# Routed experts: half of down's contraction in high and low fp32r parts, the other half left in fp32

### Which function is being tuned?

```python
def one_block(args):                      # rows of one expert
    rows, gates, e = args
    xb = x_pad[rows]                      # 128 x 1024
    h = jax.nn.silu(xb @ w_gate[e]) * (xb @ w_up[e])      # 128 x 256
    return (h @ w_down[e]) * gates[:, None]               # 128 x 1024
...
y = layer_norm(DN_ALPHA * h1 + (shared + routed))
```

### What was edited?

The first of down's two chunks is split like gate and up: ScalarE copies it and the first chunk of the transposed hidden to fp32r, VectorE subtracts for the low parts, and TensorE adds three fp32r products in place of one fp32 product for each half of the outputs. The second chunk stays as it was. Each of the four new parts has one buffer. To make room, the third down buffer moves into the space of `lru`, and `hidden` and `hidden_t` get buffers of their own.

```diff
-        self.last_down = self.sbuf(ctx, "last_down", FC * D)
...
-                     ((self.wide, RAW * W_GU), (self.wide, RAW * W_GU + FC * D), (self.last_down, 0))]
+                     ((self.wide, RAW * W_GU), (self.wide, RAW * W_GU + FC * D), (self.lru, 2 * D))]
...
-        act_g, hidden = (carve(mem.zt, D * ROWS + FF * i, FF) for i in range(2))
-        hidden_t = carve(mem.zt, D * ROWS + 2 * FF, FC, P)
+        act_g = carve(mem.zt, D * ROWS + DC * P, FF)
+        hidden, hidden_t = take("hidden", FF), take("hidden_t", FC, P)
+        d_hi, d_lo = take("down_hi", D, dt=F32R), take("down_lo", D, dt=F32R)
+        h_hi, h_lo = take("hidden_hi", P, dt=F32R), take("hidden_lo", P, dt=F32R)
...
             def down(b):
                 pe.wait_ge(s_hdr, b + 1)
-                pe.wait_ge(s_dn_w[b % RAW], 16 * (b // RAW + 1))
+                pe.wait_ge(s_dlo, b + 1)
                 for n, (read, done) in enumerate(((s_y0, s_dn0), (s_y1, s_dn1))):
                     if b:
                         pe.wait_ge(read, b)
-                    for c in range(FC):
-                        last = nc.tensor.matmul(mem.bank[4 + n][:, :], hidden_t[:, c, :],
-                                                w_dn[b % RAW][:, c, 512 * n:512 * n + 512],
-                                                start=(c == 0), stop=(c == FC - 1))
-                    last.then_inc(done, 1)
+                    at, out = slice(512 * n, 512 * n + 512), mem.bank[4 + n][:, :]
+                    nc.tensor.matmul(out, h_hi, d_hi[:, at], start=True, stop=False)
+                    nc.tensor.matmul(out, h_hi, d_lo[:, at], start=False, stop=False)
+                    nc.tensor.matmul(out, h_lo, d_hi[:, at], start=False, stop=False)
+                    nc.tensor.matmul(out, hidden_t[:, 1, :], w_dn[b % RAW][:, 1, at], start=False, stop=True)\
+                        .then_inc(done, 1)
...
+            def split_down(b):
+                act.wait_ge(s_dn_w[b % RAW], 16 * (b // RAW + 1))
+                if b:
+                    act.wait_ge(s_dn1, b)
+                nc.scalar.activation(d_hi, w_dn[b % RAW][:, 0, :], ACT.Copy).then_inc(s_dhi, 1)
...
                 split(b + 2, 0)
                 if b:
                     write_y(b - 1)
+                split_down(b)
+                act.wait_ge(s_hdt, b + 1)
+                nc.scalar.activation(h_hi, mem.bank[6][:, 0:P], ACT.Copy).then_inc(s_hhi, 1)
                 split(b + 2, 1)
...
                 split(b + 2, 0)
                 if b:
                     write_y(b - 1)
-                dve.wait_ge(s_hdt, b + 1)
+                dve.wait_ge(s_hhi, b + 1)
                 if b:
                     dve.wait_ge(s_dn1, b)
-                nc.vector.tensor_copy(hidden_t, mem.bank[6][:, 0:FC * P].rearrange("p (c i) -> p c i", c=FC))\
-                    .then_inc(s_hdr, 1)
+                nc.vector.tensor_tensor(h_lo, mem.bank[6][:, 0:P], h_hi, ALU.subtract)
+                nc.vector.tensor_copy(hidden_t[:, 1, :], mem.bank[6][:, P:2 * P]).then_inc(s_hdr, 1)
+                dve.wait_ge(s_dhi, b + 1)
+                nc.vector.tensor_tensor(d_lo, w_dn[b % RAW][:, 0, :], d_hi, ALU.subtract).then_inc(s_dlo, 1)
                 split(b + 2, 1)
```

More of the change, by code:

```diff
@@ L1543, in expert_stage @@
         rows = [carve(mem.zt, D * i, D) for i in range(ROWS)]
-        act_g, hidden = (carve(mem.zt, D * ROWS + FF * i, FF) for i in range(2))
-        hidden_t = carve(mem.zt, D * ROWS + 2 * FF, FC, P)
+        act_g = carve(mem.zt, D * ROWS + DC * P, FF)
+        hidden, hidden_t = take("hidden", FF), take("hidden_t", FC, P)
+        d_hi, d_lo = take("down_hi", D, dt=F32R), take("down_lo", D, dt=F32R)
+        h_hi, h_lo = take("hidden_hi", P, dt=F32R), take("hidden_lo", P, dt=F32R)
         y = [carve(mem.lru, D * i, D) for i in range(2)]
-        x_t = carve(mem.lru, 2 * D, DC, P)
+        x_t = carve(mem.zt, D * ROWS, DC, P)
         extra_ids = ctx.enter_context(nc.sbuf_tensor("extra_ids", [P, 4], U32))
@@ L1560, in expert_stage @@
                                           sem("hidden_transposed"), sem("hidden_t_ready"))
+        s_dhi, s_dlo, s_hhi = sem("down_hi_ready"), sem("down_lo_ready"), sem("hidden_hi_ready")
         s_dn0, s_dn1, s_y0, s_y1 = sem("down_left_ready"), sem("down_right_ready"), sem("y_left_ready"), sem("y_right_ready")
```

### Where does the old version spend its time?

How to read it: one execution, slowest core, us unless ns; L and a number is a source line. 1 busy time by engine, 2 the same in 40 slices (tenths; PEclk the granted TensorE clock), 3 DMA queues, 4 the chain that set the end, 5 groups by cost and what they waited for, 6 DMA issues and landing times. The chain is left out here.

```text
span 1693.3 us, 21070 instructions
## 1 busy us (share of the span) xinstructions
PE 1514.3 (89%) x8028; PEld 1146.0 (68%) x8028; DVE 1037.6 (61%) x1663; ACT 597.7 (35%) x855; POOL 468.2 (28%) x298
## 2 busy tenths in 40 slices
PE   7999689989899898799994599999999999999764
PEld 7999689988898886344431477677766777666421
DVE  4815998605665664144446576777777767776367
ACT  2356323322302311000000455555555555555301
POOL 2333554422142231000115233332221121232124
PEclk8999789988999996799997799999999999999986
DMA  5221112210000000711024599999999999999293
GB/s 184 88 72 66 50 62 87 87 40 1 2 1 1 1 1 13 314 53 38 29 116 152 189 367 369 372 366 376 368 366 366 365 366 360 364 364 355 99 412 119
DMA packets 53158, 313.21 MB, mean 185 GB/s; under 512 B 14928, under 2 KB 15952, under 8 KB 34320
## 3 DMA queue, kind: packets, MB, share of 16 engines
q1 hardware_dynamic: 33312, 276.16, 42.7%
q0 software_dynamic: 19760, 35.89, 5.7%
HBM read 301.33 MB, written 42.12 MB: 203 GB/s over the span
## 5 line engine op out<-in xcount | busy, mean ns | idle before, releaser
L1816 DVE TENSOR_TENSOR gate_up_lo<-wide,gate_up_hi 128x2048 fp32r<-128x2048 f32 x128 | 293.0, 2290 | 112.4 <-ACT gate_up_hi L1759 111.4
L326 PE MATMUL bank<-x_hi,w_hi 128*128 128x274 f32 x768 | 231.8, 302 | 31.0 <-POOL w_lo L288 22.2
L1759 ACT ACTIVATE gate_up_hi<-wide 128x2048 fp32r<-128x2048 f32 x128 | 244.4, 1912 | 35.6 <-PEq L1188 35.6
L328 PE MATMUL bank<-x_hi,w_lo 128*128 128x274 f32 x768 | 229.1, 298 | 0.0
L327 PE MATMUL bank<-x_lo,w_hi 128*128 128x274 f32 x768 | 228.5, 298 | 0.0
L1687 PE MATMUL bank<-gate_up_hi,rows_hi 128*128 128x512 f32 x512 | 206.4, 403 | 2.7 <-DVE rows_lo L1825 2.7
L1689 PE MATMUL bank<-gate_up_hi,rows_lo 128*128 128x512 f32 x512 | 201.1, 393 | 0.0
L1688 PE MATMUL bank<-gate_up_lo,rows_hi 128*128 128x512 f32 x512 | 200.2, 391 | 0.0
L1624 POOL DMA_INDIRECT expert_rows<-lru,slot_ids x64 | 93.0, 1453 | 331.5 <-DVE lru L1832 331.5
L326 PEld LDWEIGHTS bank<-x_hi,w_hi 128*128 128x128 f32 x768 | 151.6, 197 | 33.1 <-POOL w_lo L288 29.2
L288 POOL TENSOR_TENSOR w_lo<-w_raw,w_hi 128x1024 fp32r<-128x1024 f32 x48 | 119.3, 2487 | 190.0 <-ACT w_hi L389 190.0
(11 more groups left out here) (279 smaller groups left out, 2449.0 us busy)
## 6 DMA issues: line engine op xcount, KB each, us to landing
wide<-in_w_exp SPq DMA_DIRECT2D x64, 2048.0 KB
wide<-in_w_exp SPq DMA_DIRECT2D x43, 1024.0 KB
w_raw<-in_w_in SPq DMA_DIRECT2D x48, 512.0 KB, 3.3
last_down<-in_w_exp SPq DMA_DIRECT2D x21, 1024.0 KB
expert_rows<-expert_rows SPq DMA_DIRECT2D x8, 2048.0 KB, 13.0
wide<-in_w_out SPq DMA_DIRECT2D x1, 3584.0 KB, 20.8
wide<-in_w_out SPq DMA_DIRECT2D x1, 2560.0 KB, 12.7
zt<-in_x_t SPq DMA_DIRECT2D x2, 1096.0 KB, 7.0
```

The costliest lines, as they stand in the source:

```text
L326: nc.tensor.matmul(out, wh[:, k, :], x_hi[:, k, at], start=(k == 0), stop=False)
L328: last = nc.tensor.matmul(out, wl[:, k, :], x_hi[:, k, at], start=False, stop=(k == DC - 1))
L1759: nc.scalar.activation(half(w_hi[b % 2], u), half(w_gu[b % RAW], u), ACT.Copy).then_inc(s_whi, 1)
L1816: nc.vector.tensor_tensor(half(w_lo[b % 2], u), half(w_gu[b % RAW], u), half(w_hi[b % 2], u), ALU.subtract).then_inc(s_wlo, 1)
```

### How long did it take before?

| | |
|---|---|
| median of 3 runs | 1697.23 us (1694.03 to 1698.07) |
| the profiled execution | 1695.11 us, span 1693.3 us |
| TensorE matmul busy | 1514.3 us (89%) |
| VectorE busy | 1037.6 us (61%) |
| ScalarE busy | 597.7 us (35%) |
| GpSimd busy | 468.2 us (28%) |
| DMA | 313.21 MB, mean 185 GB/s |

### What was predicted before the run?

TensorE was taken to pace the expert stage at 10.02 us per expert; 18 to 22 us saved over 64 experts, about half of it eaten, gave 1686 us, 8 in 10 between 1670 and 1722.

### Faster or slower?

The kernel now needs 0.66% more time.

The changed kernel took 1705.05 us (median of 5 runs, 1704.51 to 1710.09) where the kernel before took 1696.35 us (5 runs, 1692.14 to 1698.07). The ratio is 1.0066, 95% interval 1.0046 to 1.0087: slower by 0.7%, where I had forecast faster.

A forecast was written before the change was run, and what follows sets the result against it.

The forecast's parts named there:

- the term of TensorE: Down on TensorE: six split and two fp32 products save 0.28 to 0.35 us per expert, 18 to 22 us in all.
- the load of ScalarE and VectorE: Expert stage: high parts add about 1.0 and 0.2 us on ScalarE; VectorE goes from 7.3 to 8.7 of 9.7 us.
- the step from the DMA share to the pace: Expert stage: faster pace needs 380 GB/s from engines 97% busy at 368 GB/s; about half the gain expected eaten.
- the DMA term: Expert stage: more DMA traffic and the new in-order work were expected to eat about half of the 18 to 22 us.
- the loss was taken as a share of the gain: Expert stage: the loss was put at about half of TensorE's 18 to 22 us gain.
- the strongest way to a slower kernel: Down waits for its late low part, or VectorE's cycle exceeds the old period: about 1722 us; slower by over 0.3%: 0.28.
- My 0.4 us per expert: Expert stage, slower case: 0.4 us more per expert would give about 1722 us.

### Why was the prediction wrong?

I had forecast 1686 us, 0.6% faster, because TensorE set the pace of the experts, the change takes 18 to 22 us of work from it, and busier DMA engines would eat about half of that. The kernel became 0.7% slower.

**The main cause.** The change makes TensorE ask for an expert every 9.68 us, in a kernel whose DMA engines bring one in about 10.0 us over a long stretch. The transfers queue up (a 1 MB load lands after 16.1 us early and 21.2 us late in the stage), the scatters of y, on the same DMA engines, land late, and with only two y buffers ScalarE stands up to 4.5 us before its y write, with down's new parts and the second split of gate and up behind it. VectorE, which follows ScalarE, is late with the low rows (the low part of the gathered token rows), and TensorE waits for them before up. The stage then runs at 10.44 us per expert, slower than DMA would need. Five runs show it. With 0.5 MB less loaded per expert, of about 3.7 MB (380 GB/s x 9.68 us), the changed kernel ran at 9.68 us to the end and took 0.9913 of the time of before (0.9879 to 0.9947). With a third y buffer the changed kernel ran at 9.68 us and then at 10.02 us, waited for weights and not for landings, and took 0.9971 (0.9954 to 0.9987). With all the new work on ScalarE and VectorE but TensorE's products as before, it took 1.0002 (0.9981 to 1.0022) without any wait for a landing. And the third y buffer in the kernel before gave 1.0008 (0.9984 to 1.0032), the smaller load in the kernel before 0.9996 (0.9971 to 1.0020), so neither is a gain by itself.

**Right: the term of TensorE.** I put down's four fp32 products at 3.43 us, two of them and six split products at 3.15 us or a little less, and the saving at 0.28 to 0.35 us per expert, 18 to 22 us in all. Undisturbed it was 10.01 - 9.68 = 0.33 us, or 21 us in 64 experts. In the traces an fp32r product of 128 x 512 is issued every 0.23 us, an fp32 one every 0.86 us, so three for one save a fifth of the time.

**Right: the load of ScalarE and VectorE.** I put VectorE at 8.7 us of 9.7 us. While nothing waited for a landing it was 34.85 us in 40 us, or 8.4 us in 9.68 us, and it fits: down's low part took 1.22 us for my 1.15 us, the high part 1.05 us for 1.0 us.

**Wrong: the step from the DMA share to the pace.** I worked out that a faster TensorE needs 380 GB/s where the engines moved 368 GB/s at 97% busy, and took it that this would eat half of the gain. The engines did move 380 GB/s, but only for the first part of the stage: 9.69 us per expert for 21 intervals, then 10.44 us for 38. The long-run rate is that of the run with the third y buffer, 364 to 368 GB/s and 10.02 us per expert, which is also the pace of the kernel before. TensorE and DMA were nearly level there, though only TensorE showed as the pacing engine. So the DMA term is not half of the gain but nearly all of it once the transfers have queued up: with the third buffer the gain is what is won before that, in the profiled runs 601.83 - 592.37 = 9.5 us between the first and the last load of down, and not 21 us. The Trainium skill (DMA: Bandwidth & Descriptors, Where 436 GB/s comes from) says that about 358 GB/s per core at the HBM side binds transfers between HBM and SBUF. The runs here are a little above it, 364 to 368 GB/s in the long run and 380 GB/s for 150 us, and these decide.

**Wrong: the loss was taken as a share of the gain.** I let DMA take about half of a gain of 18 to 22 us, so the sum could not come out slower. A limit by DMA alone would have left the kernel no slower than before, at 10.01 us. That it went to 10.44 us comes from a second step, which had no term in my sum: a landing of about 19 us with two y buffers holds the y write to one in about 10.4 us, and in-order work behind that wait is late with it. While ScalarE waits, the weight buffers are given back later, and the DMA engines carry less: 350 GB/s at a share of 0.93. Putting the y write behind down's parts, so that less waits with it, brought the ratio from 1.0066 to 1.0020 (0.9999 to 1.0041) with the wait itself left in place. I had named the start of this path as the strongest way to a slower kernel, at 0.28 for slower in all: down's low part comes late behind the landing and down waits for it. The start was right, the end was not: late in the stage down's wait for its low part is 0.12 us per expert, and 0.61 us is up's wait for the low rows, which VectorE makes behind the second split. My 0.4 us per expert meets the measured 10.44 - 10.03 = 0.41 us by luck: the prediction gives no working for it, and it holds for 38 experts only, after 21 that gained.

In the trace before, the sign was there: ScalarE waited 128.6 us in 47 of 64 y writes for a landing, although next to nothing was lost by it. I read it as a price and not as the sign of a queue that is nearly full. The Trainium skill (DMA: Bandwidth & Descriptors, Queues, rings and completion order) says that a DMA engine goes round its queues packet by packet. No run here shows the order of packets; that the scatters, on a queue of their own, landed late under more weight traffic, and in time with 0.5 MB per expert less, is compatible with it. The counts are too: from 1000 to 1160 us the loads of weights made 4660 packets and the gathers and scatters 4659, with 51.01 and 9.33 MB, so in strict turns the small ones would get on only as fast as the large ones.

**What stays open.** The waits for landings in the kernel before are in its profiled run (117.7 us from 1000 to 1550 us) but not in the run with all the new work and fp32 products, which has the same pace and moves as much. At 367 GB/s from 1320 to 1540 us that run had a scatter land a median 11.6 us after its issue, where with the third y buffer, at 367 GB/s as well, ScalarE waited for weights. So about 367 GB/s is full in one execution and not in another, and no run here explains that. Nor was it tried whether a fourth buffer for the weights would hold 9.68 us longer. The equality of the two limits at 10.01 us also is only measured, not derived.

### What carries over to other kernels?

When one engine is busy all the time and the DMA engines are at 97% with it, count both as the limit, and find what each is able to do alone (one run with fewer bytes shows it) before pricing a saving on one of them. A gain that lasted for some 20 of 64 equal steps and then turned was here the mark of transfers queueing up; compare the step time early and late, not the mean alone. Before adding in-order work behind a wait for a landing, see how long that wait already is, and give its buffer one more copy or put the work ahead of it.

### What did the runs show of the hardware that I had not expected?

- With the third y buffer the DMA engines moved 379 GB/s at a busy share of 0.97 from 1000 to 1160 us, and then only 367 GB/s at 0.95 from 1320 to 1540 us, with the same mix of 2 MB and 1 MB loads, gathers and scatters, and while the weights were waited for.
- The rate does not tell how long a transfer takes: at 370 GB/s a scatter landed a median 11.8 us after its issue in the run with fp32 products and all the new work (1000 to 1550 us), and at 369 GB/s 17.5 us in the kernel before with a third y buffer.
- In the changed kernel, late in the stage, a scatter of y of one expert took about 19 us from its issue until its buffer could be written again, although all the scatters and gathers together are about 14% of the DMA engines' time there (1200 to 1500 us).
- Three fp32r products cost 0.80 of one fp32 product of the same size (3 x 0.23 against 0.86 us), on a stage where both ran at the full granted clock.
